# Weight casts ahead of the memory projections, their low parts on VectorE, and the memory values behind the router's lists

## The diff under test

ACT casts the first four weight units right behind the router's exponential, ahead of its copies for the memory's rows, keys and values, where before they came behind those copies. Their low parts are made by DVE behind the token table, not by GpSimd; the waits of the transfers into the slots and of TensorE name DVE's signal accordingly. GpSimd's first gather comes directly behind the table, and waits for the memory's transposes (they read the memory it writes over), not for the values. On TensorE the transposes of the lists come ahead of the memory's values.

```diff
--- before.py
+++ after.py
@@ -541,7 +541,7 @@
         sp.wait_ge(*at("out_filled", 1, TT - 1))
         for n in range(N_UNITS):
             if n >= SLOTS:
-                sp.wait_ge(*(at("e_lo_po", n - SLOTS) if n - SLOTS < AHEAD else at("e_lo", n - SLOTS)))
+                sp.wait_ge(*at("e_lo", n - SLOTS))
             sp.dma_start(t.half[n % SLOTS], expert_w[n // UNITS, n % UNITS, :, :]).then_inc(*landed(f"raw{n % SLOTS}", n))
 
         sp.wait_ge(*at("e_lo", N_UNITS - 1))
@@ -900,18 +900,18 @@
             for k in range(KD):
                 mm = pe.matmul(psum[b][:, 0:MEM], w_kv[:, k, blocks(tile)], memT[:, k, :], start=k == 0, stop=k == KD - 1)
             mm.then_inc(*up("k2_filled", tile))
+        b, free = take(("top",), ("top",))
+        pe.wait_ge(*free)
+        pe.wait_ge(*at("top_list"))
+        for n, list_ in enumerate((t.val, t.idxf, t.val_r, t.idx_r)):
+            mm = pe.transpose(psum[b][:, 64 * n:64 * n + 64], list_[:, :], t.ident[0:64, 0:64])
+        mm.then_inc(*up("top_turned"))
         for m in range(2):
             b, free = take(("v2", m), ("v2", m))
             pe.wait_ge(*free)
             for k in range(KD):
                 mm = pe.matmul(psum[b][:, 0:DG], memT[:, k, blocks(m)], w_kv[:, k, DG:2 * DG], start=k == 0, stop=k == KD - 1)
             mm.then_inc(*up("v2_filled", m))
-        b, free = take(("top",), ("top",))
-        pe.wait_ge(*free)
-        pe.wait_ge(*at("top_list"))
-        for n, list_ in enumerate((t.val, t.idxf, t.val_r, t.idx_r)):
-            mm = pe.transpose(psum[b][:, 64 * n:64 * n + 64], list_[:, :], t.ident[0:64, 0:64])
-        mm.then_inc(*up("top_turned"))
 
         for event in banks.until:
             pe.wait_ge(*at(*event))
@@ -935,7 +935,7 @@
         def expert_product(n, bank, x_hi, x_lo):
             r, u = n % SLOTS, n % UNITS
             part = u % 2 if u < 8 else u // 10
-            pe.wait_ge(*(at("e_lo_po", n) if n < AHEAD else at("e_lo", n)))
+            pe.wait_ge(*at("e_lo", n))
             for k in range(4):
                 kk = 4 * part + k
                 pe.matmul(bank[:, :], x_hi[:, kk, :], t.e_hi[r][:, k, :], start=kk == 0, stop=False)
@@ -1376,6 +1376,19 @@
 
         ac.wait_ge(*at("af_sub"))
         ac.activation(af, af, ACT.Exp).then_inc(*up("af_exp"))
+
+        def split_unit(n):
+            r = n % SLOTS
+            ac.wait_ge(*at(f"raw{r}", n))
+            if n >= SLOTS:
+                ac.wait_ge(*at("e_used", n - SLOTS))
+            ac.copy(t.e_hi[r][:, :, :], e_raw[r]).then_inc(*up("e_hi", n))
+
+        for n in range(3):
+            ac.wait_ge(*at(f"xn_stored{n}"))
+        for n in range(AHEAD):
+            split_unit(n)
+
         for k2 in range(4):
             ac.wait_ge(*at("mem_turned", k2))
             ac.copy(memT[:, 2 * k2:2 * k2 + 2, :], filled("memt", k2)[:, :].rearrange("p (k n) -> p k n", k=2)).then_inc(*up("memt", k2))
@@ -1386,13 +1399,6 @@
             ac.wait_ge(*at("v2_filled", m))
             ac.copy(t.V2[:, m, :], filled("v2", m)[:, 0:DG]).then_inc(*up("v2", m))
 
-
-        def split_unit(n):
-            r = n % SLOTS
-            ac.wait_ge(*at(f"raw{r}", n))
-            if n >= SLOTS:
-                ac.wait_ge(*at("e_used", n - SLOTS))
-            ac.copy(t.e_hi[r][:, :, :], e_raw[r]).then_inc(*up("e_hi", n))
 
         def split_x(e):
             ac.wait_ge(*at("x_turned", e))
@@ -1416,8 +1422,6 @@
         ac.wait_ge(*at("logits"))
         for n in range(3):
             ac.wait_ge(*at(f"xn_stored{n}"))
-        for n in range(AHEAD):
-            split_unit(n)
         ac.wait_ge(*at("top", "tokens"))
         split_x(0)
         for e in range(NE):
@@ -2244,10 +2250,6 @@
                 po.wait_ge(*at("dec", s, d))
                 po.tensor_tensor(t.qd[d][:, :, :], t.dec[d][:, :, :], t.QT[:, :, blocks(cx)], ALU.mult).then_inc(*up("qd", s, d))
 
-        for n in range(AHEAD):
-            po.wait_ge(*at("e_hi", n))
-            po.tensor_tensor(t.e_lo[n][:, :, :], e_raw[n], t.e_hi[n][:, :, :].bitcast(F32), ALU.subtract).then_inc(*up("e_lo_po", n))
-
         def gather(e):
             if e:
                 po.wait_ge(*at("x_turned", e - 1))
@@ -2256,7 +2258,7 @@
         po.wait_ge(*at("top", "tokens"))
         for n in range(3):
             po.wait_ge(*at(f"xn_stored{n}"))
-        po.wait_ge(*at("v2", 1))
+        po.wait_ge(*at("mem_turned", 3))
         po.wait_ge(*at("x2_stored"))
         gather(0)
         gather(1)
```

## What the kernel has to compute

```python
def expert_choice(h, w_router, w_gate, w_up, w_down):
    b, l, _ = h.shape
    cap = CAP_FACTOR * l // N_EXPERTS                 # 128
    aff = jax.nn.softmax(jnp.einsum('bld,de->ble', h, w_router).astype(jnp.float32), axis=-1)
    vals, idx = lax.top_k(jnp.swapaxes(aff, 1, 2), cap)
    bidx = jnp.arange(b)[:, None, None]
    xs = h[bidx, idx]
    hid = jax.nn.silu(jnp.einsum('becd,edf->becf', xs, w_gate)) * jnp.einsum('becd,edf->becf', xs, w_up)
    y = jnp.einsum('becf,efd->becd', hid, w_down) * vals[..., None].astype(h.dtype)
    return jnp.zeros_like(h).at[bidx, idx].add(y)

def memory_cross_attention(q, mem, w_kv):
    k, v = jnp.split(mem @ w_kv, 2, axis=-1)
    ...
```

## Baseline

| | |
|---|---|
| time, median of 3 | 2066.59 us (2066.04 to 2072.58) |
| the profiled execution: its time, its span | 2069.11 us, 2067.8 us |
| busy over the span: PE, DVE, ACT, POOL | 93%, 61%, 41%, 13% |
| mean granted TensorE clock | 0.958 of full speed |

### Profiler output for the unedited kernel

One profiled execution on the slowest core, in us unless ns is written; L12 is line 12 of the kernel. 1 busy time (PEld: TensorE's weight loads), 2 busy tenths in 40 slices (PEclk: granted clock), 3 DMA queues, 4 the chain that ended last, 5 costly groups with the idle time before them and its releaser, 6 DMA issues.

```text
span 2067.8 us, 20934 instructions
## 1 busy us (share of the span) xinstructions
PE 1916.7 (93%) x8400; PEld 1438.8 (70%) x8400; DVE 1251.4 (61%) x1502; ACT 837.6 (41%) x1098; POOL 265.0 (13%) x113
## 2 busy tenths in 40 slices
PE   5999968999999999963999999999968999999998
PEld 4445568487666666843888888888847888876786
DVE  4349868674112214464889898989862476884335
ACT  4211144312111103334787878787843223324210
POOL 0100034000000000003134323414200000300003
PEclk8999989999999999976999999999978999999999
DMA  9112030461101104254999999999972111110412
GB/s 359 58 45 82 0 105 1 149 200 41 36 26 61 41 8 157 113 234 142 344 395 390 404 387 404 388 403 388 398 233 84 41 41 41 42 41 21 147 57 82
DMA packets 108403, 340.61 MB, mean 165 GB/s; under 512 B 9041, under 2 KB 53045, under 8 KB 83730
## 3 DMA queue, kind: packets, MB, share of 16 engines
q1 hardware_dynamic: 97602, 312.44, 39.7%
q0 software_dynamic: 4608, 16.78, 3.1%
q10 hardware_dynamic: 6096, 10.05, 1.3%
HBM read 313.79 MB, written 25.21 MB: 164 GB/s over the span
## 4 chain that ended last, share of the span: by engine, by line
PE 75%; DVE 6%; ACT 2%; DMA 2%; issue 1%; POOL 1%; ACTq 0%; DVEq 0%; POOLq 0%
PE bank L941 8%; PE bank L943 8%; PE bank L942 8%; PE bank L821 5%; PE bank L984 4%; PE bank L985 4%; PE bank L986 4%; PE bank L720 4%; PE bank L719 4%; PE bank L721 4%; PE bank L731 3%; PE bank L1125 2%; PE bank L1127 2%; PE bank L1126 2%; PE bank L863 1%; PE bank L864 1%
## 5 line engine op out<-in xcount | busy, mean ns | idle before, releaser
L1953 DVE TENSOR_TENSOR expert_w_lo<-wslot,expert_w_hi 128x2048 fp32r<-128x2048 f32 x188 | 422.1, 2289 | 15.1 <-ACT expert_w_hi L1395 15.1
L1395 ACT CAST expert_w_hi<-wslot 128x2048 fp32r<-128x2048 f32 x192 | 356.4, 1914 | 17.6 <-DMA wslot<-in_experts 17.2
L941 PE MATMUL bank<-expert_w_hi,expert_xT_hi 128*128 128x512 f32 x512 | 201.7, 394 | 5.4 <-DVE expert_xT_lo L1957 5.4
L943 PE MATMUL bank<-expert_w_hi,expert_xT_lo 128*128 128x512 f32 x512 | 200.0, 391 | 0.0
L942 PE MATMUL bank<-expert_w_lo,expert_xT_hi 128*128 128x512 f32 x512 | 199.8, 390 | 0.0
L984 PE MATMUL bank<-XFT_hi,block_w_hi 128*128 128x512 f32 x416 | 171.1, 411 | 5.1 <-DVE block_w_lo L1994 3.7
L985 PE MATMUL bank<-XFT_lo,block_w_hi 128*128 128x512 f32 x416 | 166.6, 401 | 0.0
L986 PE MATMUL bank<-XFT_hi,block_w_lo 128*128 128x512 f32 x416 | 166.5, 400 | 0.0
L2267 POOL DMA_INDIRECT x_rows<-expert_y,token_of_slot x16 | 126.8, 7922 | 263.2 <-DVE expert_y L1989 263.2
L719 PE MATMUL bank<-XT_hi,slot_part 128*128 128x512 f32 x320 | 131.2, 410 | 0.0
L663 PE MATMUL bank<-XT,wslot 128*128 128x512 f32 (+1 forms) x320 | 125.8, 556 | 0.0
(11 more groups left out here) (417 smaller groups left out, 3522.6 us busy)
## 6 DMA issues: line engine op xcount, KB each, us to landing
wslot<-in_experts SPq DMA_DIRECT2D x192, 1024.0 KB, 8.7
wslot<-in_w_in SPq DMA_DIRECT2D x24, 1024.0 KB, 5.2
FT<-in_w_ada SPq DMA_DIRECT2D x12, 1024.0 KB, 5.3
wslot<-in_w_in SPq DMA_DIRECT2D x4, 2048.0 KB, 13.1
wslot<-in_w_ada SPq DMA_DIRECT2D x3, 2048.0 KB, 15.5
x_rows<-in_x SPq DMA_DIRECT2D x8, 512.0 KB, 9.0
H<-in_w_ada SPq DMA_DIRECT2D x4, 1024.0 KB, 5.2
wslot<-ld_rows SPq DMA_DIRECT2D x2, 2048.0 KB, 9.2
```

The lines of the kernel that those rows point to most:

```text
L941: pe.matmul(bank[:, :], x_hi[:, kk, :], t.e_hi[r][:, k, :], start=kk == 0, stop=False)
L943: mm = pe.matmul(bank[:, :], x_lo[:, kk, :], t.e_hi[r][:, k, :], start=False, stop=kk == KD - 1)
L1395: ac.copy(t.e_hi[r][:, :, :], e_raw[r]).then_inc(*up("e_hi", n))
L1953: ve.tensor_tensor(t.e_lo[r][:, :, :], e_raw[r], t.e_hi[r][:, :, :].bitcast(F32), ALU.subtract).then_inc(*up("e_lo", n))
```

## Expected

TensorE waits for one chain, token table through gather to first product; moving GpSimd's subtractions off it brings that product from 969.8 to 954.8, 15.0 us gained, all reaching the end: 2051.8 us, range 2048.0 to 2057.0.

## Timing with the edit

Run time went down by 0.75%.

| | before | after |
|---|---|---|
| time, median of 7 | 2066.59 us (2065.46 to 2072.58) | 2051.34 us (2048.29 to 2058.11) |
| ratio, 95% interval | | 0.9925 (0.9907 to 0.9943) |
| the profiled execution: time, span | 2069.11 us, 2067.8 us | 2055.87 us, 2054.6 us |
| POOL busy | 265.0 us | 193.2 us |
| router's exponential to first product | 69.39 us | 54.48 us |

The kernel became 15.25 us faster by the medians, 0.75%. The ratio's interval stands for 12 to 19 us.

What follows compares the result with a forecast made beforehand.

Steps and rivals of the forecast that it cites:

- GpSimd's 17.87 us leave the chain, and the table's last two operations take 0.17 us: Ahead of the first gather: subtractions off the chain, table operations no longer 3.73 and 4.42 us, table ready about 939.6.
- The hold-up is GpSimd's doing: Token table on DVE: its last two operations took 3.73 and 4.42 us, not 0.17, because GpSimd was subtracting.
- The gather lands after the same 5.97 us: First expert's rows: gather issued at once behind the table at about 939.6, landed at 945.7.
- DVE's subtractions off the path: Four subtractions on DVE, 2.29 us each, run from 939.6 to 948.8 beside the gather, costing the chain nothing.
- The values run partly at the low clock and end last, at 947 to 949: Memory's values on TensorE, behind the list transposes at 938: 10.17 us instead of 7.07, ending after the gather.
- Row transposes at 948.3, first product at 954.8, 15.0 us gained: TensorE: from row transposes to first product 7.32 us, about 0.9 less with warm clock; first product 954.8 instead of 969.8.
- The whole gain reaches the end: Behind the first product: transfers keep their lead, TensorE ran without gaps, so all 15.0 us reach the kernel's end.
- The strongest other side, a late gather and a stall behind transfers at 2070 us: Gather late beside DVE's subtractions and four weight transfers, products stall behind transfers: about 2070 us; no separate chance given.

Runs made afterwards that it cites:

- second trace: Both kernels run once more, nothing edited, for another trace: changed kernel 2051.92 us against 2069.65 us; kernel before, a single execution, 2070.12 us.
- second comparison: The changed kernel timed once more, nothing edited, against the kernel before: 2051.92 us against 2069.65 us, ratio 0.9925 (0.9899 to 0.9951).

## Review

### Why the prediction was right

The measured cause first: before, GpSimd formed the low parts of four weight units, 17.9 us in a row, exactly when the list of tokens became a table. The gather of the first expert's rows stood behind this in GpSimd's queue; DVE's small operations on the table were held up beside it as well, so that the table was late too (at 947.46 in the first trace, with the queue free at 956.3; at 955.0 in a second trace, with the queue free at 954.8). Either would have held the gather, and both are gone with the subtractions. With nothing changed but these subtractions moved to DVE, behind the table, the kernel took 2051.84 us for 2065.70, and 14.1 of the 14.9 us that the whole change saves between the router's exponential and the first product were there (a second trace of both kernels gives 13.6 us for the whole change). With the whole change it took 2051.34 us for 2066.59.

- *GpSimd's 17.87 us leave the chain, and the table's last two operations take 0.17 us.* Right in both. In the changed kernel they took 0.17 us each (3.73 and 4.42 before), and the gather goes out 0.3 us behind their end.
- *The hold-up is GpSimd's doing.* Right, and sharper than I had it: a held operation ends when a subtraction ends. In the second trace of before even a copy, a cast and an operation with a scalar waited so, 3.80 to 4.54 us each for some 0.2. The list steps themselves did not: with GpSimd's subtractions laid beside them they took 37.28 us instead of 37.27.
- *The gather lands after the same 5.97 us.* Wrong: 8.2 us, since its issue, beside DVE's subtractions, took 2.92 us for 1.14; that is 1.8 of the 2.2 us, and the other 0.4 were not separated from the weight transfers that DVE's subtractions release. I had put DVE's subtractions off the path; by the issue of the gather they were on it.
- *The values run partly at the low clock and end last, at 947 to 949.* They took 8.90 us for 7.07; I had said 10.17. The traced execution of the changed kernel was 3.0 us ahead already at the router's exponential, where nothing had changed; with that added, they ended at 947.5. The gather landed last, 0.9 us behind the end of the values.
- *Row transposes at 948.3, first product at 954.8, 15.0 us gained.* By the same shift: 948.4 and 954.9, 14.9 us. That the start of the transposes came out to 0.1 us is luck: the values were forecast as the last to end, and it was the gather, 2.7 us later than forecast, while the values ended 0.8 us before the forecast start. Had the values not been moved, the late gather would have set nearly the same start: with only the values put back the first product is 0.7 us later.
- *The whole gain reaches the end.* Over the timed runs yes, as far as they can tell: 15.25 us, interval 12 to 19. In a second comparison it was 17.7 us, interval 10 to 21. In the profiled execution 4.7 us were lost between first product and last scatter, and ACT waited 49.5 us for weights. That I first took for a possible price; the kernel before, traced again, had 46.8 us of such waits and the same 558.5 us as the changed kernel in its second trace. The transfers run at about 380 to 404 GB/s in that stage, and the stage differs by 3.5 us between two traces of the kernel before. A price of 1 us or so is not excluded.
- *The strongest other side, a late gather and a stall behind transfers at 2070 us.* The gather landed 2.7 us later than forecast: 2.2 us from its own length, the rest because the table was ready 0.3 us later than forecast and the issue followed 0.3 us behind it. The values covered 1.8 us of that. No stall of its size appeared.

What the parts are worth: the low parts on DVE 14.1 us; the order of the values 0.7, from the row transposes at the higher clock (1.07 us for 1.94), less 0.2 us ahead of the gather; the earlier casts of ACT about nothing once DVE does the subtraction, since with late casts and late values the first product came 55.32 us behind the exponential, with early casts and late values 55.15. The same early casts with the subtractions left to GpSimd saved 11.8 us up to the first product and 7.9 us at the end (2057.76 us for 2065.70): they too bring the subtractions off the chain, but they open four slots early, the four transfers slow the memory's weights from 20.7 to 30.1 us, and the lists wait behind the values. In that version the new order of the values would have had more to win; the pair was not tried.

### What to carry to other kernels

Before a helper engine is given a block of work, look at what it must do next and at which small operations of its neighbour fall beside that block: 17.9 us of "free" work cost about 14 us here. A small operation that lasts 20 times as long as its like, and ends with another engine's instruction, points to its cause. Moving the block behind the chain on a faster engine (2.29 us a unit for 4.5) won; moving it behind the gather on the same engine won only 9.6 us up to the first product (7.7 at the end), since the next operation of the chain ran into it again.

### What the runs showed of the hardware

DVE and GpSimd held each other up by whole instructions. Beside GpSimd's subtractions (4.5 us each, both inputs from SBUF) DVE's `COPY` of 64x128 took 3.80 us, its `CAST` 4.54, its `TENSOR_SCALAR` 4.53, a `TENSOR_TENSOR` of 128x16 with both inputs in SBUF 3.73, 4.42 and 2.77. A split of 1.23 us took 9.44, through the rest of one subtraction and a whole further one, so the waiting engine does not always get the next turn. `TENSOR_TENSOR` with one input from a PSUM bank kept its 0.17 us, and `MAX8`, `FIND_INDEX8` and `MATCH_REPLACE8` were not slowed. The Trainium skill, SBUF — State Buffer, section "Who interferes with whom", says that a DVE instruction in a two-port mode (copies, casts and operations with a scalar can be), or with two SBUF inputs, contends with a GpSimd instruction that reads SBUF, and that the one that comes second blocks until the other is over. The rows agree with it in the small operations; the split of 9.44 us blocked longer, through a subtraction that began after it.

It works the other way too. GpSimd's first gather took 2.92 to 2.93 us to issue in the four runs where DVE's subtractions ran beside it (the changed kernel twice, the low parts on DVE alone, the values put back), and 1.14 in the four where DVE was free. Landing, from the start of the issue, took 8.1 to 8.4 us in the first four, 4.7 to 6.1 in the others; weight transfers ran beside the first four too, so only the issue is put down to DVE. (Transfers are not what lengthened the issue: it took 2.92 us in the changed kernel with the DMA engines busy to only 0.04 from 937.2 to 939.1, and 1.14 in the second trace of the kernel before with the DMA engines busy to 0.83.) In the changed kernel DVE's first subtraction ended at about 939.1 and the issue at 940.10, 1.0 us later, which fits a wait for that subtraction. The same section says that a `tensor_tensor` does not stall the transfers that GpSimd issues; for the issue time the measurement differs, by 1.8 us. The scatters later on, most of them beside four subtractions of DVE in a row, took either 3.4 or 10.0 us, in one execution now the one and now the other. They start 0.36 us behind the first of DVE's subtractions, so that 3.4 us end some 1.5 us behind the first (2.29 us) and 10.0 us some 1.5 us behind the fourth (8.89 us): they fit a wait for one subtraction or for all four. Why it is now the one and now the other is open.

Of TensorE's clock: in the changed kernel it had fallen to 0.50 (1.2 GHz) in the 8.8 idle us before the lists' transposes, and stood at 0.99 (2.4 GHz) from 939 to 945, some 3 us into the values. The keys, which began cold too, took 10.1 us for the same work that took the values 8.9.
